# Four changes of order in a decoder layer: T4's split, the down sums, the last unit's second product, Silu's table

### What does this kernel compute?

```python
def swiglu(x, w_gate, w_up, w_down):
    return (jax.nn.silu(x @ w_gate) * (x @ w_up)) @ w_down
...
        f = swiglu(rmsnorm(h, ffn1_pre_g[l]), ffn1_w_gate[l], ffn1_w_up[l], ffn1_w_down[l])
        h = h + 0.5 * rmsnorm(f, ffn1_post_g[l])
...  # token mixing (gMLP group and stick-breaking attention), then cross-attention, each with residual
        f = swiglu(rmsnorm(h, ffn2_pre_g[l]), ffn2_w_gate[l], ffn2_w_up[l], ffn2_w_down[l])
        h = h + 0.5 * rmsnorm(f, ffn2_post_g[l])
        h = rmsnorm(h, final_norm_g[l])
```

### What does the change do?

T4's split into high and low part (`t_hi("t4")`, `t_lo("t4")`) moves from ahead of the loop over products to behind the second entry of the list, product (2, 2). The down weights of chunks 0 to 3 are loaded, summed and stored in units 4, 5, 6 and 7 instead of 2, 3, 4 and 6, and the others in units 8, 10, ..., 20 as before. In unit 21, the last, product 2 comes between products 7 and 4 instead of first, and the load of down block 2 that waits for it is issued after those of blocks 3 and 4. In the second FFN a Silu of one column is put before the first one, on a scratch column.

```diff
         for u in range(2, UNITS):
-            products += [(u, 2), (u, 6), (u, 5), (u, 7)] + [(u + 1, 1)] * (u + 1 < UNITS) + [(u, 4), (u, 3)]
+            products += [(u, p) for p in ((2, 6, 5, 7) if u + 1 < UNITS else (6, 5, 7))]
+            products += [(u + 1, 1) if u + 1 < UNITS else (u, 2), (u, 4), (u, 3)]
...
-        SUMMED_AT = [2, 3] + list(range(4, UNITS - 1, 2))
+        SUMMED_AT = [4, 5, 6, 7] + list(range(8, UNITS - 1, 2))
...
             sp.wait_ge(norm0["sum_h"], NT)
-            raw_load(0)
             for u in range(3, UNITS):
...
-            for n, p in ((1, 1), (2, 2), (3, 6), (4, 5)):
+            for n, p in ((1, 1), (3, 6), (4, 5), (2, 2)):
                 sp.wait_ge(ffn["product"], NUMBER[UNITS - 1, p] + 1)
                 ring_load(n)
...
             next_left_hi(4)
-            act.wait_ge(norm0["t_raw"], 3)
-            t_hi("t4", t_raw("t4"))
...
                     next_left_hi(q + AHEAD)
+                if q == 1:
+                    act.wait_ge(norm0["t_raw"], 3)
+                    t_hi("t4", t_raw("t4"))
...
             for n in range(N_GU[1], N_DOWN[0]):
                 next_hi(n)
+
+            act.activation(small[:, 24:25], half_pow[:, 0:1], ACT.Silu)
             act.wait_ge(own_norm["rstd_h"], NORM3 + 1)
...
             next_left_lo(4)
-            dve.wait_ge(norm0["t_raw"], 3)
-            t_lo("t4", 4, t_raw("t4"))
...
                     next_left_lo(q + AHEAD)
+                if q == 1:
+                    dve.wait_ge(norm0["t_raw"], 3)
+                    t_lo("t4", 4, t_raw("t4"))
```

### What does the profiler show before the change?

The page is one execution under the profiler, slowest core; times in us unless marked ns, Lnnn a source line. Parts: engine busy times, 40 slices in busy tenths (PEclk is TensorE's granted clock), DMA queues, the critical chain, the costliest instruction groups (busy, mean ns, idle before and its releaser), DMA issues.

```text
span 999.3 us, 11840 instructions; the slowest of 8 cores (996.1 to 999.3 us)
## 1 busy us (share of the span) xinstructions
PE 977.4 (98%) x4562; PEld 804.3 (80%) x4562; DVE 651.5 (65%) x585; ACT 481.6 (48%) x617; POOL 322.2 (32%) x266
## 2 busy tenths in 40 slices
PE   6999999999999999999999999999999999999996
PEld 5877888888888888878888888888877788877885
DVE  3899776666665765764565426775374578569886
ACT  5854333333334333353446224644463576458773
POOL 0398876664664665602000000552000002010000
PEclk9999999999999999999999999999999999999998
DMA  9546656736636556568985527533562299999940
GB/s 278 184 158 232 229 203 200 230 118 200 219 129 200 163 185 200 192 200 263 296 306 185 169 92 244 189 106 99 170 206 85 70 298 303 348 338 327 325 139 21
DMA packets 55352, 202.37 MB, mean 203 GB/s; under 512 B 5248, under 2 KB 5760, under 8 KB 45440
## 3 DMA queue, kind: packets, MB, share of 16 engines
q1 hardware_dynamic: 53712, 196.37, 59.4%
q10 hardware_dynamic: 1584, 5.24, 2.1%
HBM read 160.70 MB, written 40.89 MB: 202 GB/s over the span
## 4 chain that ended last, share of the span: by engine, by line
PE 89%; DVE 4%; POOL 2%; DMA 2%; issue 1%; ACT 1%; SPq 0%; POOLq 0%; DVEq 0%; ACTq 0%
PE ps L1646 28%; PE ps L1648 28%; PE ps L1647 28%; PE ps L1881 1%; DVE left_ring L1256 1%; DMA raw<-in_x_t 1%; DMA ring_def<-in_w_in_q 1%; PE ps L1900 1%; ACT square_out L774 1%; PE ps L1892 1%; POOL sums L622 1%; POOL rstd L623 0%; DVE rights L1248 0%; POOL sums L717 0%; PE ps L1767 0%
## 5 line engine op out<-in xcount | busy, mean ns | idle before, releaser
L1646 PE MATMUL ps<-rights,left_ring 128*128 128x512 f32 x624 | 245.0, 393 | 8.8 <-DVE rights L1227 6.8
L1647 PE MATMUL ps<-rights,left_ring 128*128 128x512 f32 x624 | 243.6, 390 | 0.0
L1648 PE MATMUL ps<-rights,left_ring 128*128 128x512 f32 x624 | 243.5, 390 | 0.0
L1646 PEld LDWEIGHTS ps<-rights,left_ring 128*128 128x128 f32 x624 | 117.7, 189 | 35.3 <-issue 10.1
L1647 PEld LDWEIGHTS ps<-rights,left_ring 128*128 128x128 f32 x624 | 117.7, 189 | 24.9 <-issue 0.5
L1648 PEld LDWEIGHTS ps<-rights,left_ring 128*128 128x128 f32 x624 | 117.7, 189 | 24.7
L1256 DVE TENSOR_TENSOR left_ring<-block_sums,left_ring 128x512 fp32r<-128x512 f32 x80 | 80.7, 1019 | 23.8 <-ACT left_ring L841 23.8
L1256 DVE TENSOR_TENSOR left_ring<-unit_raw,left_ring 128x512 fp32r<-128x512 f32 x60 | 77.1, 1286 | 19.5 <-ACT left_ring L841 19.5
L841 ACT ACTIVATE left_ring<-unit_raw 128x512 fp32r<-128x512 f32 x60 | 37.6, 632 | 92.0 <-PE ps L1648 83.1
L653 POOL TENSOR_TENSOR block_sums<-unit_raw 128x512 f32<-128x512 f32 x40 | 56.2, 1404 | 45.4 <-DVE left_ring L1256 39.8
L841 ACT ACTIVATE left_ring<-block_sums 128x512 fp32r<-128x512 f32 x80 | 50.0, 626 | 32.9 <-PE ps L1648 32.0
(11 more groups left out here) (427 smaller groups left out, 2257.2 us busy)
## 6 DMA issues: line engine op xcount, KB each, us to landing
ring_def<-down_steps SPq DMA_DIRECT2D x25, 512.0 KB, 8.9
unit_raw<-in_ffn_w_gate SPq DMA_DIRECT2D x22, 512.0 KB, 6.9
unit_raw<-in_ffn_w_up SPq DMA_DIRECT2D x22, 512.0 KB, 5.6
down_raw<-in_ffn_w_down SPq DMA_DIRECT2D x11, 1024.0 KB, 9.1
down_steps<-down_sums SPq DMA_DIRECT2D x11, 1024.0 KB, 5.4
down_steps<-hid_sums SPq DMA_DIRECT2D x11, 768.0 KB, 8.7
ring_def<-in_ffn_w_gate_up SPq DMA_DIRECT2D x7, 1024.0 KB, 9.2
ring_gh<-down_steps SPq DMA_DIRECT2D x12, 512.0 KB, 8.4
```

The source lines that it names most:

```text
L1646: pe.matmul(dst, lh, rh, start=first, stop=False, skip_group_check=read_on_the_way)
L1647: pe.matmul(dst, lh, rl, start=False, stop=False, skip_group_check=read_on_the_way)
L1648: return pe.matmul(dst, ll, rh, start=False, stop=last, skip_group_check=read_on_the_way)
```

### How fast was the old version?

| | before |
|---|---|
| time, median of 3 runs | 1001.99 us (lowest 1001.76) |
| profiled execution: its time / its span | 1001.11 us / 999.3 us |
| TensorE busy (PE) | 977.4 us (98%) |
| VectorE busy (DVE) | 651.5 us (65%) |
| ScalarE busy (ACT) | 481.6 us (48%) |
| GpSimd busy (POOL) | 322.2 us (32%) |
| GpSimd, mean of a block sum / hidden sum / down sum | 1.40 / 1.77 / 1.68 us |
| TensorE busy in 0 to 40 us / 980 to 999.3 us | 31.87 / 10.40 us |

### Did it help?

About level: a run takes 0.37% less time than it did.

The changed kernel takes 997.48 us, median of 9 runs, against 1001.76 us for the kernel before on the same chips. The ratio is 0.9963 with a 95% interval of 0.9953 to 0.9972: 3.7 us less (2.8 to 4.7 us). In some executions the cores of a die run at a lower granted clock and take longer (two of the nine of the kernel before, 1059.3 and 1092.6 us); the medians are over all executions and the ratios over the others alone, so 3.7 us is not the difference of the two medians.

The account below looks back on a forecast made before the run. The prediction took TensorE as the bound, with only single stalls to win: 0.6 + 0.7 + 0.8 + 0.8 = 2.9 us, hence 999.1 us, 8 times in 10 between 997.6 and 1001.2 us.

Parts of the forecast that it names:

- What bounds the kernel: TensorE, busy 977.4 of 999.3 us, bounds every stretch the change touches; only single stalls between products can be won.
- The start of the first FFN: In unit 2 and after, two TensorE waits of 0.6 and 0.7 us go, one for each of two edits.
- the product copy: Unit 2's sixth product waits 0.6 us for a ScalarE copy queued behind T4's 1.90 us copy; moving T4 removes it.
- the later split delays nobody: T4's copy, placed behind unit 2's second product, holds up nothing, since T4 is read only four products later.
- The last unit: The fourth product waits 0.8 us for the copied sum after the seventh; putting the second product between covers it.
- The Silu table: The 1.28 us load before the first own_gate moves into ScalarE waiting time; TensorE's 0.8 us wait for own_hid_lo goes.
- Down block 2 for nothing: Loaded three products later, it still leaves some 6 us before TensorE reads it, so it costs nothing.
- The way to the other side: Units 5 and 7 carry 19.4 us of GpSimd sums in about 19.1 us; late left splits would mean 1004 us.

### Why the prediction came out as it did

The direction held, and so did the mechanism in the main, since the whole gain lies in TensorE's waits; how the two waits at the start were added up was wrong, and the size was too small. Forecast were 2.9 us less and 999.1 us, in a range of 997.6 to 1001.2 us. Measured was a ratio of 0.9963, that is 3.7 us less, and a median of 997.48 us, 0.1 us below the range; the kernel before was 0.2 us quicker in these runs (1001.76 us) than in those that the forecast started from (1001.99 us). Put on the latter, the ratio makes 998.3 us, inside the range.

- **What bounds the kernel: right.** TensorE's busy time stayed (977.4 and 977.1 us), and the whole gain lies in its waits. Only single stops were to be won.
- **The start of the first FFN: the step that failed.** TensorE stopped twice there: for ScalarE's copy of a finished product ("the product copy", 0.6 us) and, some 14 us later, for VectorE's sum into `gate_act` (0.7 us). The forecast added the two to 1.3 us, as if moving T4's split took away the first and moving the down sums the second. With both moved and nothing else, 1.9 us less were measured from VectorE's first `hid_out` (its first product of gate and up values, 56 to 59 us into the span) to the end. The two waits were one limit seen twice. VectorE took 21.6 us from that `hid_out` to the gate_act sum on every core, however long TensorE had stood at the product copy on the way (0.6 to 1.4 us). Moving T4's split alone took the first wait away and gained nothing, ratio 1.0001 (0.9991 to 1.0010): on core 0 TensorE stopped 0.85 us for T4 itself and 1.03 instead of 0.7 us for gate_act. So it is also not true that the later split delays nobody because T4 is read four products later: alone it stopped TensorE on seven of eight cores, up to 1.0 us, since VectorE's low part of T4 came too late; only with VectorE's chain shortened was that stop gone. Moving the down sums alone shortened VectorE's chain by the full 2.0 us, but the kernel gained only 0.9 us, since the product copy still held TensorE until 7.9 us after the first `hid_out`. The rule behind the sum promised 0.6 and 0.7 us for the two edits alone, where 0.0 and 0.9 us were measured; that its 1.3 us came within 0.6 us of the pair's 1.9 us was partly luck.
- **The main cause of the measured gain** is thus VectorE's chain in units 2 and 3, 21.6 us before and 19.6 us after, with T4's move as the condition for TensorE to use it. That is 1.9 of the 3.8 us between the first `hid_out` and the end. The chain is shorter because GpSimd's four down sums, 8.0 us, no longer run there, so that it twice stands still and two of VectorE's splits no longer begin beside a running sum: a left split takes 0.68 us instead of 1.77 us. That the down sums make a left split last 1.78 us was right, but only the first of the two ran beside a down sum, the second beside a block sum that they had delayed; and VectorE caught up by two splits only, as five more stay long beside block sums and hidden sums. With the load of the first down weights left at its early place and only the sums and their stores moved, the chain stayed at 19.6 us, so it was not the load.
- **The last unit: right, and under-sized.** Forecast 0.8 us; with that edit alone the wait is gone on all eight cores, and 0.9 us were gained at the median core, up to 1.1 us on four, ratio 0.9987 (0.9978 to 0.9997).
- **The Silu table: right, and slightly under-sized.** Forecast 0.8 us; alone 0.75 us at the median core and 0.9 us at the best, though its ratio of 0.9994 (0.9985 to 1.0003) does not part from one. All of the 1.28 us was not to be had, and the forecast rightly did not count on it: ScalarE had waited only 1.04 us in front of the load, and `own_gate` began 0.92 us earlier.
- **Why the single stops were sized too small:** the idle time in front of a matmul is counted from the end of the one before, shown 0.39 us long, while matmuls start every 0.23 us. In the last unit a stop of 0.78 us by the page made the next start 0.93 us late. The four stops all come some 0.15 us short by it; at the start that is not what decides, there it is the chain of VectorE.
- **Down block 2 for nothing: right.** It came three products later, and in the kernel with the last unit's edit alone TensorE has no stop between 400 and 520 us.
- **The way to the other side, stalls in the crowded units 5 and 7: did not come.** With the down sums alone moved there was no wait of TensorE between 100 and 240 us.

The sum closes: at the median core the kernels with only the two edits at the start, only the last unit's and only the table's gained 1.9, 0.9 and 0.75 us, 3.6 us together; on the best cores 1.1 and 0.9 us for the last two make it 3.9 us; and with all four 939.8 - 936.0 = 3.8 us were measured.

The Trainium skill, "SBUF — State Buffer", section "Who interferes with whom", says that a VectorE instruction with two SBUF inputs contends with a GpSimd instruction that reads SBUF, and one with a single SBUF input does not. The traces agree: the splits read two SBUF tiles and took 1.78 us beside GpSimd and 0.68 us without it, while the `hid_out` products of the same width, which read one tile from SBUF and one from PSUM (`ps`), lost nothing. In the kernel before, 412 of VectorE's `hid_out` and `gate_act` instructions of 512 columns with one input in PSUM began while a GpSimd instruction ran, over all cores, and none took more than 0.69 us. On core 0 of that kernel two `hid_out` products took 1.27 us at 62.54 us, beside a down sum, as much as the pair of splits without GpSimd (1.28 us).

The Trainium skill, "ScalarE: Activation LUTs", section "What ACT_TABLE_LOAD costs", gives about 1283 ns for the load itself; the traces agree with 1.28 us. It adds about 1380 ns of drain, which no wait here shows: in the changed kernel 0.02 us stand between the end of the copy before and the load (898.51 and 898.53 us), and 0.01 us between the load and the first Silu (899.81 and 899.82 us).

### What carries over to other kernels?

Waits of one engine inside a stretch that another engine fills without a gap are not terms of a sum: find the anchor from which the other engine runs (here the first `hid_out`), measure the chain from it to the last wait, and ask of each edit what it does to that chain. Two edits that each gain little can gain more together when two chains bind in turn, so test them as a pair before one is thrown away. When the starts of cores differ by microseconds, compare from such an anchor on: in the kernel before it brought seven of eight cores within 0.3 us, where the spans of the eight differed by 3.2 us.

### What did the runs show of the hardware that was not expected?

What a VectorE instruction with two SBUF inputs lost beside GpSimd went by who began first. In the kernel before, over all cores, 118 left splits began before the GpSimd instruction that overlapped them, and each took 0.7 us. 586 began while one was running: 347 of them took more than 1.7 us, none more than 1.8 us, and 71 still took 0.7 us. The most that was lost did not grow with the width: 1.78 instead of 0.68 us for a split of 512 columns and 3.37 instead of 2.28 us for one of 2,048 columns, 1.1 us both times.

GpSimd pays when it comes second. With only the down sums moved, the same kind of block sum took 1.30 us beside a `hid_out` product with one SBUF input, and 3.27 us when a split of 2,048 columns had begun 0.15 us ahead of it; that split kept its 2.28 us.
